# Keeping an inverse and its transpose by two products a level, in place of turning blocks on TensorE

### What is the reference?

```python
# per chunk and head: L is strictly lower triangular (64 x 64)
T = inv(I - L)                      # by doubling the block size 1, 2, 4, ... 32
T_next = T + T @ (L * low[k]) @ T   # low[k]: the part of L that level k joins
U = T @ (MT.T @ v) + (T @ A) @ H    # U feeds the state H and the output y
```

### What does the change do?

The kernel now holds both T and its transpose and updates both at each level. Levels are worked whole (8 blocks, one bank) and not in halves. T is no longer turned; instead a second chain, Z from masked L-transposed and T, copied out of PSUM by VectorE, gives the second update, which VectorE adds to T. The masks `up_b` exist for all six levels, GpSimd makes masked L and masked L-transposed at each of levels 1 to 4, each in one buffer, and ScalarE keeps one copy a level.

```diff
-        up_b = sb("up_b", [P, RC])
+        up_b = sb("up_b", [P, 6, RC])
...
-                vstep(dve, dve.scalar_tensor_tensor(out=low_b[:, k, :], in0=m_xor_c, scalar=b, in1=m_low_c, op0=ALU.is_ge, op1=ALU.mult))
-                vstep(dve, dve.scalar_tensor_tensor(out=low_b[:, k, :], in0=m_xor_c, scalar=2 * b, in1=low_b[:, k, :],
+                dve.scalar_tensor_tensor(out=low_b[:, k, :], in0=m_xor_c, scalar=b, in1=m_low_c, op0=ALU.is_ge, op1=ALU.mult)
+                vstep(dve, dve.scalar_tensor_tensor(out=up_b[:, k, :], in0=m_xor_c, scalar=b, in1=m_up_c,
+                                                    op0=ALU.is_ge, op1=ALU.mult))
...
+        w_Zb = MW.take(NB, RC)
...
-        w_T, w_Lm0, w_Lm1, w_Yb = [blocks(hT_flat[:, k * 512:(k + 1) * 512]) for k in range(4)]
+        w_T, w_Lm, w_LTm, w_Yb = [blocks(hT_flat[:, k * 512:(k + 1) * 512]) for k in range(4)]
...
-                def half_blocks(bank, h, a, b):
-                    for i in range(h * NB // 2, (h + 1) * NB // 2):
+                def each_block(bank, a, b):
+                    for i in range(NB):
...
                 for k in range(1, LEV):
-                    for h in range(2):
-                        pe.wait_ge(*at(f"rw_tt{k}", 1 if k == 1 else h + 1))
-                        if k > 1:
-                            if k == 2:
-                                pe.wait_ge(*at("rw_mv"))
-                            turn_blocks(2 + h, h, w_TTs[k % 2]).then_inc(sig(f"rw_t_psum{k}{'ab'[h]}"), 1)
-                        pe.wait_ge(*at("rw_lm", k))
-                        half_blocks(6 + h, h, w_Lms[k % 2], w_TTs[k % 2]).then_inc(sig(f"rw_y_psum{k}{'ab'[h]}"), 1)
-                    if k == 1:
-                        pe.wait_ge(*at("rw_t1"))
-                    for h in range(2):
-                        if k > 1:
-                            pe.wait_ge(*at(f"rw_t{k}{'ab'[h]}"))
-                        pe.wait_ge(*at(f"rw_y{k}{'ab'[h]}"))
-                        half_blocks(6 + h, h, w_T, w_Yb).then_inc(sig(f"rw_dt{k}"), 1)
+                    pe.wait_ge(*at(f"rw_tt{k}"))
+                    pe.wait_ge(*at("rw_lm", 2 * k - 1))
+                    each_block(6, w_Lm, w_TTs[k % 2]).then_inc(sig(f"rw_y_psum{k}"), 1)
+                    pe.wait_ge(*at(f"rw_t{k}"))
+                    if k + 1 < LEV:
+                        pe.wait_ge(*at("rw_lm", 2 * k))
+                        each_block(7, w_LTm, w_T).then_inc(sig(f"rw_z_psum{k}"), 1)
+                    pe.wait_ge(*at(f"rw_y{k}"))
+                    each_block(6, w_T, w_Yb).then_inc(sig(f"rw_dt{k}"), 1)
+                    if k + 1 < LEV:
+                        pe.wait_ge(*at(f"rw_z{k}"))
+                        each_block(7, w_TTs[k % 2], w_Zb).then_inc(sig(f"rw_dt2_{k}"), 1)
...
-                    for h in range(2):
-                        half = slice(h * NB // 2, (h + 1) * NB // 2)
-                        if k > 1:
-                            act.wait_ge(*at(f"rw_t_psum{k}{'ab'[h]}"))
-                            act.copy(w_T[:, half, :], blocks(ps[:, 2 + h, :])[:, half, :]).then_inc(sig(f"rw_t{k}{'ab'[h]}"), 1)
-                        act.wait_ge(*at(f"rw_y_psum{k}{'ab'[h]}"))
-                        act.copy(w_Yb[:, half, :], blocks(ps[:, 6 + h, :])[:, half, :]).then_inc(sig(f"rw_y{k}{'ab'[h]}"), 1)
+                    act.wait_ge(*at(f"rw_y_psum{k}"))
+                    act.copy(w_Yb, blocks(ps[:, 6, :])).then_inc(sig(f"rw_y{k}"), 1)
...
-                    if k > 2:
-                        pool.wait_ge(*at(f"rw_y_psum{k - 2}b"))
-                    pool.tensor_tensor(w_Lms[k % 2], w_L, wide(low_b[:, k, :], NB), ALU.mult).then_inc(sig("rw_lm"), 1)
+                    if k > 1:
+                        pool.wait_ge(*at(f"rw_y_psum{k - 1}"))
+                    pool.tensor_tensor(w_Lm, w_L, wide(low_b[:, k, :], NB), ALU.mult).then_inc(sig("rw_lm"), 1)
+                    if k + 1 < LEV:
+                        if k > 1:
+                            pool.wait_ge(*at(f"rw_z_psum{k - 1}"))
+                        pool.tensor_tensor(w_LTm, w_LT, wide(up_b[:, k, :], NB), ALU.mult).then_inc(sig("rw_lm"), 1)
...
-                    for h in range(2):
-                        half = slice(h * NB // 2, (h + 1) * NB // 2)
-                        dve.wait_ge(*at(f"rw_dt{k}", h + 1))
-                        dve.tensor_tensor(w_TTs[(k + 1) % 2][:, half, :], w_TTs[k % 2][:, half, :], blocks(ps[:, 6 + h, :])[:, half, :],
-                                          ALU.add).then_inc(sig(f"rw_tt{k + 1}"), 1)
+                    if k + 1 < LEV:
+                        dve.wait_ge(*at(f"rw_z_psum{k}"))
+                        dve.tensor_copy(w_Zb, blocks(ps[:, 7, :])).then_inc(sig(f"rw_z{k}"), 1)
+                    dve.wait_ge(*at(f"rw_dt{k}"))
+                    dve.tensor_tensor(w_TTs[(k + 1) % 2], w_TTs[k % 2], blocks(ps[:, 6, :]), ALU.add).then_inc(sig(f"rw_tt{k + 1}"), 1)
+                    if k + 1 < LEV:
+                        dve.wait_ge(*at(f"rw_dt2_{k}"))
+                        dve.tensor_tensor(w_T, w_T, blocks(ps[:, 7, :]), ALU.add).then_inc(sig(f"rw_t{k + 1}"), 1)
                     vstep(dve, bonus(k))
                     dve_aside(dve, k)
```

More of the change, by code:

```diff
@@ L234, in emit @@
         count_steps("rw_tensor", {"rw_loT_psum": 1, "rw_lin": 1, "rw_cum": 1, "rw_turned": 4, "rw_scores": 2,
[5 rows of a table removed]
-                                  "rw_Uv_psum": 1, "rw_WT_psum": 1,
[5 rows of a table added]
                                   "rw_dH1": 1, "rw_WH1": 1, "rw_dH2": 1, "rw_WH2": 1, "rw_dH3": 1, "rw_WH3": 1, "rw_RH": 1,
@@ L243, in emit @@
         count_steps("rw_scalar", {"rw_lora": 1, "rw_sig": 2, "rw_g": 1, "rw_total": 1, "rw_cend": 1, "rw_exp": 1, "rw_kkrt": 1,
-                                  "rw_AT": 1, "rw_L": 1, "rw_y1a": 1, "rw_y1b": 1, "rw_mv": 1,
-                                  "rw_t2a": 1, "rw_y2a": 1, "rw_t2b": 1, "rw_y2b": 1, "rw_t3a": 1, "rw_y3a": 1, "rw_t3b": 1, "rw_y3b": 1,
-                                  "rw_t4a": 1, "rw_y4a": 1, "rw_t4b": 1, "rw_y4b": 1, "rw_t5a": 1, "rw_y5a": 1, "rw_t5b": 1, "rw_y5b": 1,
+                                  "rw_AT": 1, "rw_L": 1, "rw_y1": 1, "rw_mv": 1, "rw_y2": 1, "rw_y3": 1, "rw_y4": 1, "rw_y5": 1,
                                   "rw_WT": 1, "rw_sd": 1})
         count_steps("rw_vector", {"rw_loT": 1, "rw_logit": 1, "rw_lw": 1, "rw_kk2": 1, "rw_rkab": 1, "rw_BT": 1,
[2 rows of a table removed]
[3 rows of a table added]
                                   "rw_H2": 1, "rw_U2": 1, "rw_H3": 1, "rw_U3": 1, "rw_cent": 1, "rw_var": 1})
-        count_steps("rw_pool", {"rw_lm": 5})
+        count_steps("rw_pool", {"rw_lm": 9})
         count_steps("nsa_tensor", {"nsa_blkT": 1, "nsa_k": 1, "nsa_qr": 1, "nsa_q": 1, "nsa_hidT": 1, "nsa_cmp": 1,
@@ L932, in masks_dve @@
                 b = float(1 << k)
-                if k == 0:
-                    vstep(dve, dve.scalar_tensor_tensor(out=up_b[:], in0=m_xor_c, scalar=b, in1=m_up_c, op0=ALU.is_ge, op1=ALU.mult))
-                    vstep(dve, dve.scalar_tensor_tensor(out=up_b[:], in0=m_xor_c, scalar=2 * b, in1=up_b[:], op0=ALU.is_lt, op1=ALU.mult))
-                vstep(dve, dve.scalar_tensor_tensor(out=low_b[:, k, :], in0=m_xor_c, scalar=b, in1=m_low_c, op0=ALU.is_ge, op1=ALU.mult))
-                vstep(dve, dve.scalar_tensor_tensor(out=low_b[:, k, :], in0=m_xor_c, scalar=2 * b, in1=low_b[:, k, :],
+                dve.scalar_tensor_tensor(out=low_b[:, k, :], in0=m_xor_c, scalar=b, in1=m_low_c, op0=ALU.is_ge, op1=ALU.mult)
+                vstep(dve, dve.scalar_tensor_tensor(out=up_b[:, k, :], in0=m_xor_c, scalar=b, in1=m_up_c,
+                                                    op0=ALU.is_ge, op1=ALU.mult))
+                dve.scalar_tensor_tensor(out=low_b[:, k, :], in0=m_xor_c, scalar=2 * b, in1=low_b[:, k, :],
+                                         op0=ALU.is_lt, op1=ALU.mult)
+                vstep(dve, dve.scalar_tensor_tensor(out=up_b[:, k, :], in0=m_xor_c, scalar=2 * b, in1=up_b[:, k, :],
                                                     op0=ALU.is_lt, op1=ALU.mult))
@@ L2567, in emit @@
         w_WT = w_lw.rearrange("p t n -> p (t n)").rearrange("p (h n) -> p h n", h=HP)
-        w_T, w_Lm0, w_Lm1, w_Yb = [blocks(hT_flat[:, k * 512:(k + 1) * 512]) for k in range(4)]
+        w_T, w_Lm, w_LTm, w_Yb = [blocks(hT_flat[:, k * 512:(k + 1) * 512]) for k in range(4)]
         w_L, w_LT = [blocks(z[:, k, 0:512]) for k in range(2)]
-        w_Lms = [w_Lm0, w_Lm1]
         w_mv = w_loT[:, 0:2, :].rearrange("p t n -> p (t n)")
@@ L2844, in half_blocks @@
                     return mm
[L2846 to L2851, removed]
-                for k in range(1, LEV):
-                    for h in range(2):
-                        pe.wait_ge(*at(f"rw_tt{k}", 1 if k == 1 else h + 1))
-                        if k > 1:
-                            if k == 2:
-                                pe.wait_ge(*at("rw_mv"))
```

(17 more changed lines are left out.)

### What did one profiled run look like?

How to read it: one execution, slowest core, us unless ns; L and a number is a source line. 1 busy time by engine, 2 the same in 40 slices (tenths; PEclk the granted TensorE clock), 3 DMA queues, 4 the chain that set the end, 5 groups by cost and what they waited for, 6 DMA issues and landing times.

```text
span 2413.6 us, 30101 instructions
## 1 busy us (share of the span) xinstructions
PE 2303.7 (95%) x12162; PEld 1877.1 (78%) x12162; DVE 1828.2 (76%) x1897; ACT 1479.5 (61%) x1469; POOL 28.7 (1%) x33
## 2 busy tenths in 40 slices
PE   7989998999999998988999998899999999999997
PEld 6777877888888887776788776678888888888885
DVE  5875658888888887766454577687988878888885
ACT  5345537777777776545443654477776767777765
POOL 0100000000000000010000001000000000000000
PEclk9989998999999999999999999899999999999999
DMA  9434445999999997606455551279999989999991
GB/s 231 129 108 149 151 158 192 363 366 358 369 355 369 355 370 251 208 4 199 155 194 170 167 164 62 83 256 362 355 358 367 357 298 348 359 365 356 367 342 65
DMA packets 281223, 617.57 MB, mean 256 GB/s; under 512 B 31849, under 2 KB 130409, under 8 KB 243697
## 3 DMA queue, kind: packets, MB, share of 16 engines
q1 hardware_dynamic: 279664, 611.33, 73.5%
q10 hardware_dynamic: 1408, 4.19, 0.4%
HBM read 612.34 MB, written 1.05 MB: 254 GB/s over the span
## 4 chain that ended last, share of the span: by engine, by line
PE 86%; DVE 9%; ACT 4%; issue 2%; DMA 0%; DVEq 0%; ACTq 0%; SPq 0%
PE ps L569 25%; PE ps L570 25%; PE ps L571 24%; DVE ring_parts L593 3%; PE ps L2162 1%; ACT high_parts L589 1%; PE ps L2843 1%; PE ps L2132 1%; PE ps L3132 1%; PE ps L2133 1%; DVE arena L3389 1%; PE ps L2176 0%; PE ps L675 0%; PE ps L2177 0%; PE ps L1082 0%
## 5 line engine op out<-in xcount | busy, mean ns | idle before, releaser
L593 DVE TENSOR_TENSOR ring_parts<-ring,high_parts 128x2048 fp32r<-128x2048 f32 (+1 forms) x574 | 1283.1, 2274 | 172.7 <-ACT high_parts L589 172.2
L589 ACT CAST high_parts<-ring 128x2048 fp32r<-128x2048 f32 (+1 forms) x574 | 1078.6, 1897 | 185.3 <-PE ps L571 181.1
L571 PE MATMUL ps<-high_parts,arena_parts 128*128 128x512 f32 (+2 forms) x1560 | 618.5, 396 | 0.0
L569 PE MATMUL ps<-high_parts,hT_parts 128*128 128x512 f32 (+2 forms) x1120 | 455.7, 407 | 28.2 <-DVE ring_parts L593 9.8
L570 PE MATMUL ps<-ring_parts,hT_parts 128*128 128x512 f32 (+2 forms) x1120 | 444.2, 397 | 0.0
L569 PE MATMUL ps<-high_parts 128*128 128x512 f32 x912 | 365.2, 400 | 0.0
L570 PE MATMUL ps<-ring_parts,high_parts 128*128 128x512 f32 x912 | 359.3, 394 | 0.0
L571 PE MATMUL ps<-high_parts 128*128 128x512 f32 x912 | 356.5, 391 | 0.0
L571 PEld LDWEIGHTS ps<-high_parts,arena_parts 128*128 128x128 f32 x1560 | 298.9, 192 | 68.7
L569 PE MATMUL ps<-high_parts,arena_parts 128*128 128x512 f32 x744 | 294.5, 396 | 7.2 <-DVE arena_parts L1878 2.9
L570 PE MATMUL ps<-ring_parts,arena_parts 128*128 128x512 f32 x744 | 293.8, 395 | 0.0
(11 more groups left out here) (533 smaller groups left out, 1791.3 us busy)
## 6 DMA issues: line engine op xcount, KB each, us to landing
ring<-in_moe_w SPq DMA_DIRECT2D x248, 1024.0 KB, 5.2
ring<-in_w_gate SPq DMA_DIRECT2D x64, 1024.0 KB, 5.5
ring<-in_w_up SPq DMA_DIRECT2D x64, 1024.0 KB, 5.4
ring<-in_w_down SPq DMA_DIRECT2D x64, 1024.0 KB, 5.3
ring<-in_w_in SPq DMA_DIRECT2D x104, 256.0 KB, 4.4
ring<-in_ffn_w SPq DMA_DIRECT2D x44, 512.0 KB, 4.9
ring<-in_w_in SPq DMA_DIRECT2D x20, 1024.0 KB, 5.7
ring<-in_moe_w SPq DMA_DIRECT2D x32, 512.0 KB, 5.0
```

The source lines that it names most:

```text
L569: pe.matmul(dst, a_hi, b_hi, start=first, stop=False, skip_group_check=True)
L571: return pe.matmul(dst, a_lo, b_hi, start=False, stop=last, skip_group_check=True)
L589: act.copy(high_flat(p), raw_flat(p)).then_inc(upper, 1)
L593: dve.tensor_tensor(raw_flat(p, ring_parts_flat), raw_flat(p), f32(high_flat(p)), ALU.subtract).then_inc(split, 1)
```

### How fast was the old version?

| | |
|---|---|
| time, median of 3 runs | 2415.54 us (2415.43 to 2415.81) |
| the profiled execution's own time | 2415.43 us |
| its span in the trace | 2413.6 us |
| TensorE matmul busy | 2303.7 us (95%) |
| VectorE busy | 1828.2 us (76%) |
| ScalarE busy | 1479.5 us (61%) |
| GpSimd busy | 28.7 us (1%) |
| chain that ended last | TensorE 86%, VectorE 9%, ScalarE 4% |

### Did it help?

Run time went up by 0.69%.

| | before | after |
|---|---|---|
| time, median | 2415.68 us (4 runs) | 2432.84 us (4 runs, 2431.18 to 2433.49) |
| ratio after to before | | 1.0069, 95% interval 1.0057 to 1.0082 |
| the profiled execution's own time | 2415.43 us | 2434.41 us |
| its span | 2413.6 us | 2432.6 us |

A forecast was written before the change was run, and what follows sets the result against it. The prediction took the levels' chain of waits to lie almost wholly on TensorE; 2.1 + 1.3 + 0.6 + 0.8 = 4.8 us a layer, 9.6 for two, gave 2425 us, 8 times in 10 within 2420 to 2431.

The forecast's parts named there:

- the last one: End of the kernel: the levels' whole loss, 9.6 us for two layers, should reach it, the weight ring being full.
- The added sets of products: TensorE, RWKV levels: one more set in levels 2 to 4, +2.1 us a layer; two in level 1, +1.3.
- level 5 even: Level 5: loses one set, 0.9 us, but its whole-bank copy and add no longer overlap anything; about even.
- VectorE and GpSimd: RWKV levels: VectorE's new copy behind the rotation, 0.6 us a layer, and GpSimd slowing VectorE, 0.8 us a layer.
- the copy of Z behind the rotation: Level 4, VectorE: rotation of the queries lies ahead of the copy; about 0.6 us lost a layer.
- GpSimd's interference: RWKV levels: VectorE operations from SBUF to SBUF run slower while GpSimd makes masked products; 0.8 us a layer.
- The ring of weights absorbs nothing: Weight loading during the levels: the ring is full meanwhile, so all of the 9.6 us should reach the end.
- Nothing changes elsewhere: Outside the RWKV levels: the sum held no term there, only 4.8 us a layer in the levels, 9.6 for two.

The follow-up runs named there:

- light GpSimd products: Kernel after, with GpSimd's masked products of levels 2 to 5 made for one of 8 blocks and zeros at level 1; 2428.27 us, ratio 1.0044.
- both: Kernel before, with the update products T Y repeated in both layers, 10.2 us of added matmuls in all; 2428.51 us, ratio 1.0040.

### Why was the prediction wrong?

The prediction was slower by 9.6 us, 4.8 in each layer's levels, and 2425 us within 2420 to 2431. The direction held; the time was 2432.84 us. Cut at the same instructions, the two traces show the loss of 19.0 us as 12.15 us in the two layers' levels and 7.0 us between and behind them, where the instructions are unchanged, less 0.2 us ahead of them. The main cause is the work that the prediction named, more products for TensorE and a copy of Z that it waits for; the second is TensorE's granted clock. The step that failed is the last one, by which the loss in the levels reaches the end and nothing else changes: 7.0 us came on top, in stretches that ran for longer at the lower clock. Beside it the wait for VectorE was put too low.

- **The added sets of products: near, in the sum.** The prediction counted one set of 32 matmuls more in levels 2 to 4 and two in level 1, with 0.6 us of idle time filled, and level 5 even: 2.1 + 1.3 = 3.4 us a layer. With the change in place, Z copied by ScalarE and the clock at 1.00, the levels took 26.76 us against 23.18 for the kernel before in its second layer: 3.58 us. These hold 0.60 us that belong to the next term, a wait for VectorE's add at level 4.
- **VectorE and GpSimd: right mechanism, too small.** The prediction gave 0.6 us for the copy of Z behind the rotation and 0.8 us for GpSimd's interference, 1.4 in all. TensorE stood idle ahead of the second update for 0.76 us at level 3 and 1.53 us at level 4, 2.3 us a layer. Levels 3 to 5 went from 14.96 to 12.98 us when ScalarE copied Z, 1.98 us less, and to 13.1 us when GpSimd's products were cut to an eighth. The two terms overlap, as either remedy alone wins about the whole; a single rotation step grew from 0.18 to 1.27 us and another from 0.29 to 1.24.
- **The clock inside the levels: left out of the sum.** Level 1 has TensorE idle while VectorE prepares T. In the second layer its step took 9.36 us at a granted clock of 0.82 after the change; in the run with light GpSimd products, at 1.00, levels 1 and 2 took 14.0 us together against 15.3, so the clock cost up to 1.3 us there (GpSimd's two products at level 1 were also 0.25 us shorter each in that run). In the first layer the kernel before had already paid: its levels 1 and 2 took 14.89 us at 0.79 and 0.75, against 13.00 at 1.00 in the second layer. That is why the first layer's loss is 5.04 us and the second's 7.11, for levels that take 30.1 and 30.3 us now. That it paid there is no property of the work: in the traced execution of a kernel with the same instructions up to that place, the 88 matmuls between the end of level 1 and the update products of level 2 took 3.56 us at 0.94 in place of 5.00 us at 0.63.
- **The ring of weights absorbs nothing: right.** No stretch behind the levels came out shorter by more than 0.14 us in any traced run.
- **Nothing changes elsewhere: wrong, and the largest miss.** Between the two layers 2.84 us were lost and behind the second 4.16. The router and gathering of the second expert stage, the same 54 matmuls, took 21.48 us at a granted clock of 0.60 in place of 18.71 us at 0.73. The change touches none of these instructions. With 5.1 us of repeated products added to the first layer of the kernel before and nothing else, the second layer's levels took 25.34 us in place of 23.18, the first two steps at 0.79 and 0.76 in place of 1.00, 2.55 us were lost between the layers, and the time was 2426.18 us: by the ratio 8.7 us (6.0 to 11.6) above the kernel before for 5.1 us of work. So a delay alone makes the time grow by more than its own length.
- **Chance has a part in the number.** Of 31 runs of the kernel before, the 17 with a mean granted clock of 0.980 or more took 2413.76 to 2416.15 us and the other 14 took 2418.76 to 2423.12 us, 2420.75 in the middle. None of 22 runs of the kernel after reached 0.980, and their median is 2433.50 us. At like clocks the change thus costs some 12.8 us, near the 12.15 of the levels; the rest of the 17.2 goes with a clock that the kernel before had in half of its runs and the kernel after in none. In the traced run with Z on ScalarE, which had that clock, the unchanged stretches lost nothing (0.14 us or less) and the span grew by 5.3 us only, while other runs of the same kernel took up to 2436.33 us at 0.973.

The clock shows just two levels in these traces, 1.00 and 0.50. The Trainium skill, "TensorE: Matmul & The Clock Gate", Part 1, names these two states of the gate, 1.2 and 2.4 GHz, and says that one kernel can spend a different number of matmuls at the lower one from run to run. The traces agree with the first part; with the second agree the mean clocks of the unchanged kernel, 0.975 to 0.983 over 31 runs.

In short: of 19.0 us, about 7.2 are the added sets with the waits that stay (2 x 3.58), about 4 the copy of Z held on VectorE (2 x 2.0), 7.0 the clock in untouched stretches; the rest is the clock at level 1, a gain in the first layer and a loss in the second, and small terms. What remains open is what decides which stretches meet the lower clock, and so how much another delay would lose: between and behind the levels the traced executions of the four experiments lost 2.5 us (one layer delayed, and 2.2 us more in the second layer's levels), 4.1 us (both), nothing (Z on ScalarE) and 5.4 us (light GpSimd products).

### What carries over to other kernels?

Before a copy goes onto an engine's queue, look at what stands ahead of it there in program order, and at whether GpSimd runs meanwhile: here a 0.67 us copy stopped TensorE for up to 1.53 us, and ScalarE, busy for 3.08 of 14.96 us at levels 3 to 5, could take it. A stage that is moved by a few microseconds can pay for it in stages that are not changed, where TensorE has idle time and its granted clock is not always 1.00; for a forecast of under one per cent, widen the range by what the trace shows such stretches to cost at the lower clock. To part the two, repeat harmless work in the old kernel, compare the clock stretch by stretch, and read the mean clock of every run of both kernels, as one traced execution of each can differ by chance.

### What did the hardware show?

- Two VectorE operations with both inputs in SBUF that began beside a GpSimd product of two SBUF inputs ended only when that product did. A 128x32 step of the rotation ran from 1048.52 to 1049.79 us (1.27 us), GpSimd's product from 1048.47 to 1049.74 us; a 128x128 step from 1053.52 to 1054.76 us (1.24 us), GpSimd's product from 1053.18 to 1054.62 us. VectorE's copy of Z, whose input is in PSUM, was not delayed: it took 0.67 us beside the next GpSimd product. The Trainium skill, "GPSIMD Engine Reference", Specifications, says that the two engines share their SBUF interfaces and contend when a VectorE instruction has two SBUF inputs; this trace agrees, with 1.27 us against 0.18 for the same step while GpSimd was idle.
- The same matmuls, between the same waits, ran at a granted clock of 1.00 in one kernel and 0.76 in the other, which differs in 5.1 us of matmuls some 400 us ahead of them: level 2 of the second layer took 5.29 and 6.95 us.
- One kernel's time goes with its mean granted clock: 2413.76 to 2416.15 us at 0.980 to 0.983, 2418.76 to 2423.12 us at 0.975 to 0.979, with no run between the two groups in 31.
